# Retrieval stage of a two-layer trunk: diagonals directly behind their products, routing in seven steps two tiles ahead

## The edit

VectorE now makes the diagonals of group g after the dots of group g, and not after those of g+1. The routing of a tile is cut into seven steps (two halves of the keys, first and second eight of the pairs, the one-hot masks, the index sum, the end), one step to a group, placed between a group's dots and its diagonals; the steps run from group 3 of the tile two before it to group 1 of the tile before it. The first two tiles are routed before the first dots. ScalarE's gelu and exp follow the new order. TensorE makes a head's queries in four parts of 8 matmuls, after the last two and the first two groups of a head, and the key scores after the third.

```diff
--- before.py
+++ after.py
@@ -606,17 +606,14 @@
                     nc.scalar.activation(gel[g % NBUF], dots[g % NBUF], ACT.Gelu).then_inc(s_gel, 1)
 
                 route_exp(0, 0)
-                gelu(0)
+                route_exp(0, 1)
                 for g in range(LGROUPS):
                     h, gi = g // HGROUPS, g % HGROUPS
-                    if g + 1 < LGROUPS:
-                        gelu(g + 1)
-                    if gi == 2:
-                        route_exp(h, 1)
-                    if gi == 5 and h + 1 < HEADS:
+                    gelu(g)
+                    if gi % GROUPS == GROUPS - 1 and h + 1 < HEADS:
+                        route_exp(h + 1, gi // GROUPS)
+                    if gi == 2 and h + 1 < HEADS:
                         q_evac(h + 1)
-                    if gi == GROUPS + 2 and h + 1 < HEADS:
-                        route_exp(h + 1, 0)
 
 
         @block.tensor
@@ -805,14 +802,15 @@
                             i = mm(bank(B_SC)[:, a * P:(a + 1) * P], qT[:, a, 0:P], keysT[:, a, :], start=True, stop=True)
                         i.then_inc(s_psc0, 1)
 
-                def queries(h, a):
-
-                    if a == 0:
+                def queries(h, part):
+
+                    a, k0 = part // 2, part % 2 * (KC // 2)
+                    if part == 0:
                         pe.wait_ge(s_r[0], h * 16 + 16 * ((HEADS - 1) * l))
-                    for k in range(KC):
+                    for k in range(k0, k0 + KC // 2):
                         i = mm(bank(B_Q)[:, a * T:(a + 1) * T], ringv[0][:, k, a * P:(a + 1) * P], hT[:, k, :],
                                start=(k == 0), stop=(k == KC - 1))
-                    if a == 1:
+                    if part == 3:
                         i.then_inc(s_chunk, 1)
 
                 def key_scores(h):
@@ -848,14 +846,17 @@
                 for a in range(2):
                     i = mm(bank(B_SC)[:, (2 + a) * P:(3 + a) * P], qT[:, a, P:T], keysT[:, a, :], start=True, stop=True)
                 i.then_inc(s_psc, 1)
+                for part in range(2):
+                    queries(1, part)
                 for g in range(LGROUPS):
                     h, gi = g // HGROUPS, g % HGROUPS
                     expert_sum(g)
-                    if h + 1 < HEADS:
-                        if gi in (2, 3):
-                            queries(h + 1, gi - 2)
-                        if gi == 5:
-                            key_scores(h + 1)
+                    if gi < 2 and h + 1 < HEADS:
+                        queries(h + 1, 2 + gi)
+                    if gi == 2 and h + 1 < HEADS:
+                        key_scores(h + 1)
+                    if gi >= HGROUPS - 2 and h + 2 < HEADS:
+                        queries(h + 2, gi - (HGROUPS - 2))
 
 
         @block.vector
@@ -1228,7 +1229,7 @@
                     top16(sv[:, a, :], iu[:, a, :], bank(B_SC)[:, o:o + P], wk,
                           h + (HEADS * l + 1) if t == 1 and a == 1 else None)
 
-                def route_pairs(h, t):
+                def pairs_first(h, t):
 
                     ch.sync()
                     cv = cand.rearrange("p (a b) -> p a b", a=TOPK)
@@ -1236,7 +1237,17 @@
                     ch(v.tensor_tensor(cv, sv[:, 0, :].unsqueeze(2).to_broadcast([P, TOPK, TOPK]),
                                        sv[:, 1, :].unsqueeze(1).to_broadcast([P, TOPK, TOPK]), ALU.add))
                     ch.sync()
-                    top16(ts[:], pos[:], cand, cand2)
+                    top8(ts[:, 0:8], pos[:, 0:8], cand)
+
+                def pairs_second(h, t):
+
+                    ch.sync()
+                    ch(v.match_replace(out=cand2, in_to_replace=ts[:, 0:8], in_values=cand, imm_value=-3.4e38))
+                    ch.sync()
+                    top8(ts[:, 8:16], pos[:, 8:16], cand2)
+
+                def pairs_onehot(h, t):
+
                     ch.sync()
                     sts(rmx[:, 0:1], ts[:, 0:1], -1.0, None, ALU.mult, ALU.bypass).then_inc(s_rmx, 1)
                     ch(sts(ab[:, 0, :], pos[:], 4, None, ALU.logical_shift_right, ALU.bypass))
@@ -1246,17 +1257,20 @@
                     ch.sync()
                     ch(v.tensor_tensor(oneh, abf[:].unsqueeze(3).to_broadcast([P, 2, TOPK, TOPK]),
                                        iota16[:].unsqueeze(1).unsqueeze(1).to_broadcast([P, 2, TOPK, TOPK]), ALU.is_equal))
+
+                def pairs_index(h, t):
+
                     ch.sync()
                     ch(v.tensor_tensor(oneh, oneh, idf[:].unsqueeze(2).to_broadcast([P, 2, TOPK, TOPK]), ALU.mult))
                     ch.sync()
                     ch(v.tensor_reduce(red[:], oneh, AX, ALU.add))
+
+                def route_end(h, t):
+
                     ch.sync()
                     ch(stt(idfl[:], red[:, 0, :], float(P), red[:, 1, :], ALU.mult, ALU.add))
                     ch.sync()
-
-                def route_end(h, t, first=False):
-
-                    if not first:
+                    if h or t:
 
                         dve.wait_ge(s_vacc, h * HGROUPS + (summed(l) + (t - 1) * GROUPS))
                     sts(idx[t][:], idfl[:], float(NEXP * l), None, ALU.add, ALU.bypass).then_inc(s_route, 1)
@@ -1264,6 +1278,23 @@
                     ch(v.reciprocal(rmx[:, 1:2], rmx[:, 1:2]))
                     ch.sync()
                     ch(sts(gate[t][:], ge[:], rmx[:, 1:2], None, ALU.mult, ALU.bypass))
+                    ch.sync()
+
+                def route_step(tile, n):
+
+                    h, t = tile // NT, tile % NT
+                    if n < 2:
+                        route_half(h, t, n, tile == 0)
+                    elif n == 2:
+                        pairs_first(h, t)
+                    elif n == 3:
+                        pairs_second(h, t)
+                    elif n == 4:
+                        pairs_onehot(h, t)
+                    elif n == 5:
+                        pairs_index(h, t)
+                    elif n == 6:
+                        route_end(h, t)
 
                 def dot_group(g):
                     t, b = g // GROUPS % NT, g % NBUF
@@ -1297,30 +1328,21 @@
                     ch.sync()
                     return v.tensor_tensor(xs[:, t, :], xs[:, t, :], tok[:, t, :], ALU.add)
 
-                route_half(0, 0, 0, True)
-                route_half(0, 0, 1, True)
-                route_pairs(0, 0)
-                route_end(0, 0, True)
-                ch.sync()
-                dot_group(0)
+                for tile in range(NT):
+                    for n in range(7):
+                        route_step(tile, n)
                 for g in range(LGROUPS):
-                    h, t, q = g // HGROUPS, g // GROUPS % NT, g % GROUPS
+                    tile, q = g // GROUPS, g % GROUPS
+                    dot_group(g)
                     if g == LGROUPS - 4:
                         ch(add_experts(0))
                         ch.sync()
                         ch(dot(tok[:, 0, :], xs[:, 0, :], xs[:, 0, :], ms[:, 0:1]))
-                    if g + 1 < LGROUPS:
-                        dot_group(g + 1)
-                    nh, nt = (h, 1) if t == 0 else (h + 1, 0)
-                    if nh < HEADS:
-                        if q == 0:
-                            route_half(nh, nt, 0)
-                        elif q == 1:
-                            route_half(nh, nt, 1)
-                        elif q == 2:
-                            route_pairs(nh, nt)
-                            route_end(nh, nt, False)
-                            ch.sync()
+
+                    if q >= 3 and tile + 2 < NT * HEADS:
+                        route_step(tile + 2, q - 3)
+                    elif q < 3 and 0 < tile < NT * HEADS - 1:
+                        route_step(tile + 1, q + 5)
                     diag_group(g)
 
                 add_experts(1).then_inc(s_peer, 1)
```

## What the kernel has to compute

```python
def peer_ffn(h, w_query, sub_keys, u_tab, v_tab):
    q = (xt @ w_query).reshape(T, PEER_HEADS, 2, PEER_DHALF)
    s = jnp.einsum('thpd,pkd->thpk', q, sub_keys)
    s_a, i_a = lax.top_k(s[:, :, 0], PEER_TOPK)
    s_b, i_b = lax.top_k(s[:, :, 1], PEER_TOPK)
    cand_s = (s_a[..., :, None] + s_b[..., None, :]).reshape(T, PEER_HEADS, n_cand)
    cand_i = (i_a[..., :, None] * PEER_NKEYS + i_b[..., None, :]).reshape(T, PEER_HEADS, n_cand)
    top_s, pos = lax.top_k(cand_s, PEER_TOPK)
    idx = jnp.take_along_axis(cand_i, pos, axis=-1)
    gate = jax.nn.softmax(top_s, axis=-1)
    ...
        u = u_tab[ib]
        act = jax.nn.gelu(jnp.einsum('thkd,td->thk', u, xb), approximate=False)
        return jnp.einsum('thk,thkd->td', gb * act, v_tab[ib])
```

## The kernel as it stood

| | |
|---|---|
| time, median of 3 | 2363.36 us |
| span of the profiled execution | 2369.8 us |
| PE busy | 1949.1 us, 82% |
| DVE busy | 1605.5 us, 68% |
| indirect DMA queue (q0) | 536.90 MB, 55.9% of 16 engines' span |
| chain that ended last | PE 53%, DMA 19%, DVE 18% |
| expert sums, L834 | 2048 matmuls, 996.4 us; idle before them 320.6 us, ended by DVE M L870 |
| dots, L876 on wall | 512, 607.1 us; idle before them 347.9 us, ended by the gathers |
| diagonals, L870 | 512, 153.7 us, 346 ns each |

### Profiler output for the unedited kernel

The page is one execution under the profiler, slowest core; times in us unless marked ns, Lnnn a source line. Parts: engine busy times, 40 slices in busy tenths (PEclk is TensorE's granted clock), DMA queues, the critical chain, the costliest instruction groups (busy, mean ns, idle before and its releaser), DMA issues.

```text
span 2369.8 us, 21502 instructions
## 1 busy us (share of the span) xinstructions
PE 1949.1 (82%) x6404; PEld 1142.5 (48%) x6404; DVE 1605.5 (68%) x4494; ACT 369.3 (16%) x833; POOL 577.3 (24%) x588
## 2 busy tenths in 40 slices
PE   1999999848878878778769999997678878878776
PEld 1777777534424333334346777765334424434332
DVE  5376776766686786776734676666677686786775
ACT  1222322110010010110012232230010010010110
POOL 2000000023433433334300000000443433334432
PEclk9999999968989989979989999999788989989989
DMA  9065355359999999999963335532999999999996
GB/s 385 29 243 196 150 185 226 106 240 381 395 417 378 402 410 383 399 394 385 407 272 131 136 143 202 198 114 65 392 402 393 401 418 384 396 412 397 388 410 268
DMA packets 130663, 712.89 MB, mean 301 GB/s; under 512 B 12816, under 2 KB 33552, under 8 KB 65040
## 3 DMA queue, kind: packets, MB, share of 16 engines
q0 software_dynamic: 73728, 536.90, 55.9%
q1 hardware_dynamic: 56848, 174.97, 19.6%
HBM read 710.78 MB, written 1.05 MB: 300 GB/s over the span
## 4 chain that ended last, share of the span: by engine, by line
PE 53%; DMA 19%; DVE 18%; issue 4%; POOL 3%; SPq 1%; ACT 0%; DVEq 0%; POOLq 0%
PE PS L834 20%; DMA wall<-in_peer_uv,idx 18%; PE PS L657 11%; PE PS L662 8%; PE PS L667 4%; PE PS L813 4%; DVE wall L876 3%; POOL wall L478 3%; PE PS L727 2%; PE PS L673 1%; DVE pos L1207 1%; DVE ts L1204 1%; DVE M L1250 1%; DVE M L1247 1%; DVE red L1252 1%
## 5 line engine op out<-in xcount | busy, mean ns | idle before, releaser
L834 PE MATMUL PS<-wall,M 128*128 128x512 f32 x2048 | 996.4, 643 | 320.6 <-DVE M L870 320.5
L876 DVE CUSTOM_DVE_ANT_0 wall<-wall,tok 128x1024 f32<-128x1024 f32 x512 | 607.1, 1223 | 348.4 <-DMA wall<-in_peer_uv,idx 347.9
L834 PEld LDWEIGHTS PS<-wall,M 128*128 128x128 f32 x2048 | 414.3, 207 | 874.7 <-issue 473.0
L478 POOL DMA_INDIRECT wall<-in_peer_uv,idx x512 | 539.5, 1054 | 848.7 <-PE PS L834 670.9
L657 PE MATMUL PS<-hT,wall 128*128 128x256 f32 x1280 | 286.4, 384 | 2.5 <-issue 2.5
L657 PEld LDWEIGHTS PS<-hT,wall 128*128 128x128 f32 x1280 | 244.5, 192 | 38.2 <-issue 3.3
L449 POOL TENSOR_SCALAR rsb<-ms 128x4 f32<-128x4 f32 (+2 forms) x23 | 5.3, 230 | 931.7 <-DVE ms L876 931.7
L662 PE MATMUL PS<-wall,hT 128*128 128x512 f32 x512 | 224.7, 592 | 0.0
L606 ACT ACTIVATE dg<-dg 128x2 f32<-128x2 f32 x256 | 52.2, 204 | 1088.4 <-DVE dg L876 1088.4
L870 DVE TENSOR_SCALAR M<-ident,dg,gate 128x128 f32<-128x128 f32 x512 | 153.7, 346 | 1.4 <-DVE gate L870 0.2
L662 PEld LDWEIGHTS PS<-wall,hT 128*128 128x128 f32 x512 | 96.2, 190 | 108.9 <-issue 108.1
(11 more groups left out here) (208 smaller groups left out, 1605.4 us busy)
## 6 DMA issues: line engine op xcount, KB each, us to landing
wall<-in_w_in SPq DMA_DIRECT2D x128, 704.0 KB, 11.0
braw<-in_ada_rows SPq DMA_DIRECT2D x80, 512.0 KB, 4.6
ring<-in_peer_w_query SPq DMA_DIRECT2D x14, 1024.0 KB
wall<-in_w_out SPq DMA_DIRECT2D x2, 4096.0 KB, 16.5
wall<-in_peer_uv,idx POOLq DMA_INDIRECT x512
wall<-in_ada_rows SPq DMA_DIRECT2D x6, 1024.0 KB, 13.5
pwt<-in_pool_w SPq DMA_DIRECT2D x8, 256.0 KB, 4.7
wall<-in_peer_w_query SPq DMA_DIRECT2D x2, 1024.0 KB, 5.4
```

The costliest lines, as they stand in the source:

```text
L478: nc.gpsimd.indirect_dma_start(out=pair_rows[b][s], out_offset=None, in_=uv_rows, in_offset=bass.IndirectOffsetOnAxis(ap=idx[t][:, k:k + 1 ...
L834: i = mm(bank(B_ACC + 2 * t + hf), diag[:, b, s, :], pair_rows[b][s][:, D + hf * 512:D + (hf + 1) * 512], start=False, stop=(g // HGROUPS ...
L876: return v.tensor_tensor_reduce(out=o, in0=a, in1=b, scale=1.0, scalar=0.0, op0=ALU.mult, op1=ALU.add, accum_out=acc)
```

## On the chip

The kernel now needs 1.7% less time.

The changed kernel takes 2319.16 us (median of 4, 2316.3 to 2324.41) against 2359.84 us (median of 4) for the kernel before: ratio 0.9828, 95% interval 0.9803 to 0.9853, or 41 us less. The profiled execution's span went from 2369.8 to 2322.7 us.

A forecast was written before the change was run, and what follows sets the result against it. The retrieval was taken as bound by its gathers, with dips costing up to 77 us. About 59 us gained in pace, less about 5 us a layer for the start, mostly hidden, summed to -50 us: 2314 us, between 2294 and 2342.

The forecast's parts named there:

- the gathers set the pace of the retrieval: In the retrieval gathers set the pace, but not always: 419 GB/s without routing, 328 GB/s some 15 us after a burst.
- The chain of cause: Once a tile, routing holds VectorE, diagonals wait, TensorE's clock falls to 0.50, and its backlog holds buffers; up to 77 us.
- one cure for the dips: In the retrieval, splitting the bursts and freeing diagonals from the next group's data together bring 5.2 us a group.
- The term of pace: Retrieval groups go from 5.43 to 5.2 us each, which over 256 groups gives back about 59 us.
- The term for the start: Routing two tiles before the first dots costs about 5 us in each layer, mostly hidden behind six prefetched groups.
- the sum of 50 us: Whole kernel: the pace gain of about 59 us less the cost of routing two tiles first comes to -50 us.
- VectorE's share: In the retrieval VectorE's work does not shrink: about 4.6 us a group, under 5.0 with gelu waits, below DMA's 5.13.
- The risk named: In the retrieval VectorE's order becomes the pace, waiting for key scores and gelu: 5.6 us a group, about 2407 us.

## Review

### Why the prediction was right, and which of its steps were off

The forecast was 2314 us, between 2294 and 2342, and faster by over 1%; the kernel takes 2319 us, 1.7% less. Point by point:

- That the gathers set the pace of the retrieval, and were starved in part of it, was right. This is the main cause of the outcome: they now run without dips, at 419 and 418 GB/s in the two retrievals where they had 396 and 399; of 205 windows of 6 us, 29 were under 350 GB/s before and none is now. The time from the first group's dots to the last group's fell in layer 0 from 693.8 us (506.44 to 1200.27) to 669.5 us (504.84 to 1174.33), and in layer 1 from 681.3 us (1666.44 to 2347.72) to 660.6 us (1641.58 to 2302.20): 45.0 us of the 47.1 by which the spans of the two profiled executions differ (the medians differ by 41).
- The chain of cause was right: a piece of routing of about 6.5 us leaves TensorE without work, its clock falls to 0.50, and the backlog then holds buffers. The last link is seen in the trace before, where GpSimd, behind the burst that ended at 1055.74 us, stands waiting for sums before it can issue the next gathers:

```profile
1063.06 0.94 POOL L478 DMA_INDIRECT wall<-in_peer_uv,idx  x1 [8.62 <-PE PS L834]
1069.95 0.94 POOL L478 DMA_INDIRECT wall<-in_peer_uv,idx  x1 [4.72 <-PE PS L834]
1076.84 0.94 POOL L478 DMA_INDIRECT wall<-in_peer_uv,idx  x1 [4.70 <-PE PS L834]
```

  That the fallen clock carries it was shown by a run that left the old order and the old routing in place and only gave TensorE short unused matmuls in the gap: the clock in the retrievals rose from 0.90 to 1.00 and the time fell to 2328.4 us, from 2369.0 on that chip. The Trainium skill describes the same of a matmul kernel that waits for data between its blocks ("TensorE: Matmul & The Clock Gate", section "HAM oscillation — how this bites in real kernels": every block behind such a wait starts at half clock). The trace agrees for the long waits: a group's sum behind a wait of 4.95 us began at a granted clock of 0.50 and took 5.87 us, where it takes 3.70 us at 1.00.
- The prediction named the routing in steps and the earlier diagonals as one cure for the dips, with no price for either. The runs show that each alone gives most of the gain. With the routing in seven steps alone the kernel took 2324.9 us, with the diagonals behind their own dots alone 2321.7 us, against 2365.6 before on that chip. So the starvation needed two things together: the clock that falls behind the burst, and diagonals that wait for the next group's data. The steps act on the first (windows of 6 us at a clock of 0.60 or less fell from 21 to 1 of 205), the order on the second.
- Each alone leaves some dips: 7 of the 205 windows are under 350 GB/s with the steps alone, 6 with the order alone, 9 with the unused matmuls, and the mean rate is 412 to 414 GB/s. Whether the two parts together save more time than one is not settled. With both of them and the queries in two lumps the kernel took 2317.5 us, 52 less than before on its chip; the whole change gave 41 us, no more than either part. The four query parts alone were not run.
- With the diagonals moved and the burst left in place the clock was still 0.92, and the time was as short as with the steps, where it was 0.97. So here the fallen clock costs next to nothing where the buffers cover it.
- The term of pace was too large. The forecast took 5.43 us a group from 600 us in the middle of layer 0, and 5.2 afterwards, and with 256 groups made 59 us of it. Over the whole of each layer the groups came every 5.46 and 5.36 us before and every 5.27 and 5.20 us after (the times above divided by 127), which is 45 us. The middle of layer 0 leaves out groups that are slow in both kernels: the last one of that layer comes 8.4 us behind the one ahead of it before, and 8.7 us after.
- The term for the start was too large. Routing two tiles before the first dots was to cost about 5 us in each layer, mostly hidden, yet the sum of 50 us carries nearly all of it. The first dots came 10.25 us after the first gather was issued, instead of 9.51, in layer 0, and 10.39 instead of 8.99 in layer 1: the second tile was routed while the first rows were on their way, a time in which VectorE had idled 10.11 us in layer 0. The first sum even came earlier, 13.6 us after that gather instead of 19.1 in layer 0, since its diagonals no longer waited for the second group and a routing piece. The gain of the pace was put too high and the cost of the start too high, so that the total of 50 us against 41 looks better than its terms.
- VectorE's share was about right: 4.6 us a group forecast, and groups in a row that waited for no data began 4.34 to 4.59 us apart. The risk named, that it would stand in line for key scores and gelu, was real and small: 19.3 us of waits for key scores and 6.3 us for gelu in 630 us of layer 0, while it still waited 114.6 us for the gathers.

### What to carry to other kernels

When several repairs of one stage each seem to explain its stalls, try each alone. Here three unrelated ones (an earlier release of buffers, shorter steps, a clock held up) gave 41 to 44 us each, so their gains do not add up: each took the stage from 396 to between 412 and 414 GB/s, with 419 reached at best. Look for the burst of the engine that stands between the landing of a buffer's data and its release, and for what the engine behind it does when its work comes back. Read how long a layer took as a whole before multiplying a pace from its middle.

### What the runs showed of the hardware that was not expected

Filler matmuls paid for themselves on an engine that was already busy 80% of the retrieval: TensorE's busy time in 630 us of layer 0 rose from 501 to 598 us, and the kernel became 41 us faster. The filler filled gaps in which the engine stood still (its idle time in front of the sums fell from 128.6 to 14.0 us), and the sum behind the burst took 3.70 us instead of 5.87.
